# Split filler weights stored in a scratch by the first token group and loaded by the other three

**Trace summary.** One profiled execution on the slowest core, in us unless ns is written; L12 is line 12 of the kernel. 1 busy time (PEld: TensorE's weight loads), 2 busy tenths in 40 slices (PEclk: granted clock), 3 DMA queues, 4 the chain that ended last, 5 costly groups with the idle time before them and its releaser, 6 DMA issues.

```text
span 2928.5 us, 49821 instructions
## 1 busy us (share of the span) xinstructions
PE 2860.8 (98%) x20331; PEld 2366.0 (81%) x20331; DVE 1471.2 (50%) x2140; ACT 1017.3 (35%) x1859; POOL 1207.5 (41%) x1021
## 2 busy tenths in 40 slices
PE   6999999999999999999999999999999999999999
PEld 5888888888888888777777777777777777899887
DVE  8332221101046666656666666666666786444433
ACT  6541111111134444344444444444444564111221
POOL 5432331111145454455545555455555565444200
PEclk9999999999999999999999999999999999999999
DMA  7533342212355446754566555764457548656543
GB/s 240 202 139 119 132 130 64 79 69 71 126 190 176 157 152 194 263 176 158 170 227 243 175 168 179 245 219 166 137 178 216 173 138 250 205 148 224 165 151 108
DMA packets 393810, 492.24 MB, mean 168 GB/s; under 512 B 27664, under 2 KB 253584, under 8 KB 393200
## 3 DMA queue, kind: packets, MB, share of 16 engines
q1 hardware_dynamic: 359040, 378.53, 41.0%
q0 software_dynamic: 34544, 110.52, 10.2%
HBM read 365.38 MB, written 123.60 MB: 167 GB/s over the span
## 4 chain that ended last, share of the span: by engine, by line
PE 91%; DVE 4%; DMA 1%; issue 1%; ACT 1%; POOL 0%; SPq 0%; DVEq 0%; ACTq 0%; POOLq 0%
PE prj_bank L396 8%; PE prj_bank L394 8%; PE prj_bank L395 8%; PE stk_g_bank L879 7%; PE stk_g_bank L881 7%; PE stk_g_bank L880 7%; PE stk_turn_bank L953 5%; PE stk_z L926 5%; PE stk_o_bank L970 5%; PE stk_z L908 4%; PE out_y L2122 3%; PE out_y L2123 3%; PE out_y L2124 3%; PE stk_o_bank L979 2%; PE stk_z L939 2%
## 5 line engine op out<-in xcount | busy, mean ns | idle before, releaser
L1191 POOL TENSOR_TENSOR stk_beta<-stk_beta,stk_left 128x1024 f32<-128x1024 f32 (+4 forms) x160 | 275.9, 1724 | 533.9 <-DVE stk_left L1093 533.9
L394 PE MATMUL prj_bank<-hidden_hi,w_hi 128*128 128x512 f32 (+2 forms) x1200 | 432.7, 361 | 0.0
L396 PE MATMUL prj_bank<-hidden_hi,w_lo 128*128 128x512 f32 (+2 forms) x1200 | 429.0, 358 | 0.0
L395 PE MATMUL prj_bank<-hidden_lo,w_hi 128*128 128x512 f32 (+2 forms) x1200 | 428.6, 357 | 0.0
L879 PE MATMUL stk_g_bank<-hidden_hi,w_hi 128*128 128x512 f32 (+2 forms) x1088 | 408.3, 375 | 1.5 <-ACT stk_g_out L1015 1.3
L881 PE MATMUL stk_g_bank<-hidden_hi,w_lo 128*128 128x512 f32 (+2 forms) x1088 | 391.9, 360 | 0.0
L880 PE MATMUL stk_g_bank<-hidden_lo,w_hi 128*128 128x512 f32 (+2 forms) x1088 | 390.7, 359 | 0.0
L1176 POOL TENSOR_TENSOR w_lo<-w_raw,w_hi 128x1024 fp32r<-128x1024 f32 x110 | 273.9, 2490 | 27.3 <-ACT w_hi L1022 25.5
L1093 DVE TENSOR_TENSOR_SCAN stk_left<-stk_rest,stk_left 128x513 f32<-128x513 f32 x192 | 257.6, 1382 | 7.7 <-ACT stk_rest L1038 7.6
L396 PEld LDWEIGHTS prj_bank<-hidden_hi,w_lo 128*128 128x128 f32 x1200 | 226.0, 188 | 28.5
L395 PEld LDWEIGHTS prj_bank<-hidden_lo,w_hi 128*128 128x128 f32 x1200 | 226.2, 189 | 27.5
(11 more groups left out here) (278 smaller groups left out, 5422.1 us busy)
## 6 DMA issues: line engine op xcount, KB each, us to landing
w_raw<-in_w_in SPq DMA_DIRECT2D x142, 512.0 KB, 3.8
stk_kd<-in_cache_sb_k SPq DMA_DIRECT2D x64, 1024.0 KB, 5.6
stk_vd<-in_cache_sb_v SPq DMA_DIRECT2D x64, 1024.0 KB, 7.7
scratch_zT<-stk_g_out POOLq DMA_DIRECT2D x84, 256.0 KB, 2.5
out_gate<-scratch_zT SPq DMA_DIRECT2D x24, 768.0 KB, 5.0
scratch_zT<-prj_z POOLq DMA_DIRECT2D x36, 256.0 KB, 2.3
out_u_raw<-scratch_uT SPq DMA_DIRECT2D x9, 1024.0 KB, 10.4
nrm_x<-in_x_prompt SPq DMA_DIRECT2D x16, 512.0 KB, 3.8
```

Source lines behind the costliest of these rows:

```text
L394: pe.matmul(out, w_hi[u][:, k, :], hi[:, k, :], start=k == 0, stop=False)
L395: pe.matmul(out, w_hi[u][:, k, :], lo[:, k, :], start=False, stop=False)
L396: last = pe.matmul(out, w_lo[u][:, k, :], hi[:, k, :], start=False, stop=k == KC - 1)
L1191: pool.tensor_tensor(bt, bt, left[prompts.index(n) % 2][:, :, 1:keys + 1], ALU.mult).then_inc(a_done, 1)
```

**Starting point.**

| | before |
|---|---|
| time, median of 3 runs | 2931.59 us (2928.33 to 2932.55) |
| profiled execution, its own time | 2930.27 us |
| span of the profiled execution | 2928.5 us |
| TensorE busy | 2860.8 us (98%) |
| VectorE busy | 1471.2 us (50%) |
| GpSimd busy | 1207.5 us (41%) |
| ScalarE busy | 1017.3 us (35%) |
| moved by DMA | 492.24 MB, 168 GB/s mean |

**Computes.**

```python
z = rmsnorm(x, g) @ w_in          # 1024 -> 7424 columns
qa, ka, va, ga, qb, kb, vb, gb, qc, gc, gm = split(z)
# stick-breaking attention B (q/k/v 8x64), also against a cache of 4096 rows for the 8 requests
s = einsum('bqhd,bshd->bhqs', qb, kb) * d ** -0.5
suffix = reversed exclusive cumsum of log_sigmoid(-s) over causal keys
ob = einsum('bhqs,bshd->bqhd', where(causal, exp(log_sigmoid(s) + suffix), 0), vb)
# later: gate = sigmoid(gm), 3 x 1024 columns; qc, 512 columns, feeds the memory attention
```

**Change tried.** In the first token group each chunk is loaded raw and split as before, and GpSimd then also stores both parts into a DRAM scratch `w_split`. In the other three groups SyncE loads the two parts straight into `w_hi` and `w_lo`, after the matmuls that used that buffer pair last and after the store of the chunk; ScalarE and GpSimd have no split there. A split chunk of those groups is requested one chunk later than a raw one was, since it goes into the pair that the matmuls read.

```diff
@@ -694,6 +694,7 @@
         o_added, o_taken, gated = (m.sem(x) for x in ("o_added", "o_taken", "gated"))
         od_stored = m.sem("od_stored")
         w_loaded, w_hi_done, w_lo_done = m.sem("w_loaded"), m.sem("w_hi_done"), m.sem("w_lo_done")
+        w_stored, split_loaded = ([m.sem(f"{n}{u}") for u in (0, 1)] for n in ("w_stored", "split_loaded"))
         g_summed, g_emptied, g_stored, g_halved = (m.sem(x) for x in ("g_summed", "g_emptied", "g_stored", "g_halved"))
         lead_stored = [m.sem(f"lead_stored{i}") for i in range(4)]
         slab_loaded = [m.sem(f"slab_loaded{k}") for k in range(KC // 2)]
@@ -782,9 +783,16 @@
                 sp.dma_start(kn[a][:, :, :], d["zT"][KB:KB + 4, :, first:first + DT].rearrange("c p n -> p c n")).then_inc(qd_loaded[a], 16)
 
             def load_w(x):
-                c = filler[x % GC_N]
-                wait(sp, w_lo_done, x - 2)
-                sp.dma_start(w_raw[:, :, :], w_in[:, :, c * P:c * P + P]).then_inc(w_loaded, 16)
+
+                if x < GC_N:
+                    wait(sp, w_lo_done, x - 2)
+                    sp.dma_start(w_raw[:, :, :], w_in[:, :, filler[x] * P:filler[x] * P + P]).then_inc(w_loaded, 16)
+                    return
+                sp.wait_ge(g_summed, w_last[x - 2] + 1)
+                for u in (0, 1):
+                    sp.wait_ge(w_stored[u], 32 * (GC_N // 2) if x >= GC_N + 2 else 32 * ((x - 2) // 2 + 1) if u == x % 2 else 32)
+                for part, dst in enumerate((w_hi[x % 2], w_lo[x % 2])):
+                    sp.dma_start(f32(dst[:, :, :]).rearrange("p k n -> p (k n)"), d["w_split"][part, x % GC_N, :, :]).then_inc(split_loaded[x % 2], 16)
 
             def load_hidden(v, k0):
                 if k0 == 0:
@@ -835,13 +843,17 @@
             load_new(0, 1)
             for x in range(5, 3 + sum(p < LEAD for p in w_last)):
                 load_w(x)
-            for s in range(N + LAG_O):
+            for s in range(N + LAG_O + 1):
                 if s - 1 in half_at:
                     load_hidden(half_at[s - 1], 0)
                 if s - 1 in ended_at and ended_at[s - 1] in turn_over:
                     load_hidden(turn_over.index(ended_at[s - 1]) + 1, KC // 2)
-                if s - 1 in ended_at and ended_at[s - 1] in w_last and w_last.index(ended_at[s - 1]) + 3 < WN:
-                    load_w(w_last.index(ended_at[s - 1]) + 3)
+                if s - 1 in ended_at and ended_at[s - 1] in w_last:
+                    x = w_last.index(ended_at[s - 1])
+                    if x + 3 < GC_N:
+                        load_w(x + 3)
+                    if GC_N <= x + 2 < WN:
+                        load_w(x + 2)
                 if s < N:
                     if s in last_of_batch and units[s][0] + 1 < ROUNDS:
                         load_new(units[s][0] + 1, units[s][2])
@@ -858,7 +870,7 @@
                     load_early()
                 if n - 2 in last_of_tile and units[n - 2][2] % 4 == 3 and 4 * units[n - 2][0] + units[n - 2][2] // 4 + 2 < 16:
                     load_gate(4 * units[n - 2][0] + units[n - 2][2] // 4 + 2)
-            assert len(rest_of_gates) == KEEP and all(w_last.index(p) + 3 >= WN for p in range(rest_of_gates[0][0], GN) if p in w_last)
+            assert len(rest_of_gates) == KEEP and all(w_last.index(p) + 2 >= WN for p in range(rest_of_gates[0][0], GN) if p in w_last)
 
         @block.tensor
         def _(pe):
@@ -868,7 +880,10 @@
                 if k0 == 0:
                     if x < 2:
                         pe.wait_ge(prj["w_lo_done"], prj["chunks"] - 1 + x)
-                    wait(pe, w_lo_done, x - 1)
+                    if x < GC_N:
+                        wait(pe, w_lo_done, x - 1)
+                    else:
+                        pe.wait_ge(split_loaded[x % 2], 32 * ((x - GC_N) // 2 + 1))
                     if p >= 1 and bank_before(p) >= 0:
                         pe.wait_ge(g_emptied, bank_before(p) + 1)
                 out = bank_of(p)[:, 0:w]
@@ -1019,11 +1034,12 @@
                     act.wait_ge(prj["w_loaded"], prj["raw_loaded"])
                 wait(act, w_loaded, 16 * (x - 2))
                 act.wait_ge(g_summed, w_last[x - 2] + 1)
+                act.wait_ge(w_stored[x % 2], 32 * (x // 2))
                 act.activation(w_hi[x % 2][:, :, :], w_raw[:, :, :], ACT.Copy).then_inc(w_hi_done, 1)
 
             def after_piece(p):
                 empty(p)
-                if p in w_last and w_last.index(p) + 2 < WN:
+                if p in w_last and w_last.index(p) + 2 < GC_N:
                     round_w(w_last.index(p) + 2)
 
             def sigmoids(n):
@@ -1175,11 +1191,18 @@
                 pool.wait_ge(w_hi_done, x - 1)
                 pool.tensor_tensor(w_lo[x % 2][:, :, :], w_raw[:, :, :], f32(w_hi[x % 2][:, :, :]), ALU.subtract).then_inc(w_lo_done, 1)
 
+            def store_split(x):
+                for part, src in enumerate((w_hi[x % 2], w_lo[x % 2])):
+                    pool.dma_start(d["w_split"][part, x, :, :], f32(src[:, :, :]).rearrange("p k n -> p (k n)")).then_inc(w_stored[x % 2], 16)
+
             def after_piece(p):
                 store_gates(p)
-                if p in w_last and w_last.index(p) + 2 < WN:
+                if p in w_last and w_last.index(p) + 2 < GC_N:
+                    x = w_last.index(p) + 2
                     pool.wait_ge(g_summed, p + 1)
-                    rest_w(w_last.index(p) + 2)
+                    rest_w(x)
+                    pool.wait_ge(w_lo_done, x - 1)
+                    store_split(x)
 
             def multiply(n):
                 r, kind, a, b = units[n]
@@ -1205,6 +1228,9 @@
                     pool.wait_ge(gated, 4 * x + 4)
                     pool.dma_start(d["uT"][4 + r, :, 512 * (x % 4):512 * (x % 4) + 512], gate[x % 2][:, :]).then_inc(u_stored[x % 2], 16)
 
+            pool.wait_ge(prj["w_lo_done"], prj["chunks"])
+            store_split(0)
+            store_split(1)
             for p in range(LEAD):
                 after_piece(p)
             pool.wait_ge(masks, 3)
@@ -2160,6 +2186,7 @@
     scratch("od", [DB, P, P])
     scratch("hid", [2, 3, KC, P, 512])
     scratch("qk_split", [2, 8, P, SEQ])
+    scratch("w_split", [2, 28, P, KC * P])
     with ExitStack() as top:
         block = top.enter_context(nc.Block())
 
```

**Effect.** Slower: a run takes 0.74% more time than it did.

After the change the kernel takes 2949.52 us (median of 4 runs, 2945.75 to 2952.57), against 2929.96 us of the kernel before beside it: the ratio is 1.0074, 95% interval 1.0062 to 1.0087. It is 19.6 us slower. The profiled execution took 2947.82 us, its span is 2946.0 us.

The account below looks back on a forecast made before the run. The prediction took TensorE to set the time, busy for 1289.68 of 1300 us. About 2 us back from lighter engines and 4 us lost to waits gave 2933 us, range 2921 to 2949 us.

Parts of the forecast that it names:

- the term for waits: Split loads of the later groups and stores of the first: waits of 0 to 8 us in all, about 4 us lost.
- The rows from which it took TensorE's idle time: Over 1300 us of the stage TensorE is busy for 1289.68 us, leaving at most 10.3 us to give back.
- TensorE's clock: Over the same 1300 us of the stage, TensorE's granted clock was read as 1.00.
- The strongest way to a slower kernel: Later groups: a third of 84 loads 1 us late behind cache blocks, 28 us lost, 2960 us; slower overall had chance 0.31.
- the 6 us that the prediction allowed for both: Later groups: a chunk's two 512 KB halves land together in about 6 us, 12 to 14 us behind a cache block.
- The 13 us that the prediction read: Later groups: at least 13 us between one chunk's end and the next but one's start, so nearly all loads land in time.
- The gain: Later groups: without rounding and subtraction for 84 chunks, lighter engines shorten a few attention waits, 0 to 4 us, about 2 back.

**Why the prediction was wrong.**

The main cause of the outcome: the 28 MB of split stores in the first group slow the other transfers on the path there, and TensorE waits. With these stores alone added to the kernel before, it took 2953.44 us against 2928.04 us, 25.4 us more; with the new loads alone, 2924.05 us, 4.0 us less.

- The forecast was 2933 us, no change, with 2921 to 2949 us as its range; 2949.52 us was measured, a ratio of 1.0074 (1.0062 to 1.0087). The step that failed is the term for waits, put at 0 to 8 us "in all, the stores of the first group included"; the stores alone measured 25.4 us. They were counted in bytes and got no price of their own; what their traffic would hold up was not asked. The rows from which it took TensorE's idle time began at 900 us, but the stores begin at 800 us, and 10.6 of the 24.4 us that the first group lost were lost by 867 us. Filler pieces pass through one output buffer, and ScalarE waits for its store to land before it empties the next piece. That wait went from 54.1 us in 12 times to 105.6 us in 21 times, and the 192 KB gate store landed in 5.7 us instead of 4.3. TensorE's own wait for ScalarE's emptying went from 1.3 us in all to 12.3 us: in the kernel before most of ScalarE's waits had ended in time, and the later landings used up that room.

- How much goes through that buffer: with a second output buffer the kernel after took 2934.27 us and the kernel before 2922.62 us, so the change still cost 11.7 us instead of 19.6, and some 8 us go through the single buffer. In the middle of the group, from 859 to 1176 us of the kernel before, the stores cost 9.3 us with one buffer and nothing with two. The rest has other ways. At the entry of the stage, 821 to 859 us, 10.6 us are lost, and 11.3 us with the second buffer: ScalarE waits 8.4 us for a raw weight chunk (4.3 us before), and TensorE 4.5 us for ScalarE. At the group's end, where the second buffer was not in use, 4.5 us go, with a wait of TensorE of 3.6 us (1.4 us before) for a cache block that landed 13.75 us after its issue (11.57 us before). That the stores cause these two follows from the kernel with the stores alone added, whose ScalarE empties the group's last piece 21.8 us behind the kernel before, as against 21.9 us in the kernel after. Which of the stores delay the raw chunk was not settled: leaving out those of the first two chunks left its wait at 8.6 us.

- Part of the loss is TensorE's clock, which the forecast read as 1.00 and put no price on. At the entry the granted clock is 0.86 where it was 1.00 before; so for part of that stretch TensorE ran at 1.2 instead of 2.4 GHz, and the same matmuls kept it busy for 37.87 us instead of 33.08. At the group's end it is 0.93, and they took 44.22 us instead of 41.90. These are 7.1 us of the 24.4 us that the first group lost; 16.2 us are idle time. The longest waits of its weight loads at the entry, just before the clock fell, were 4.79 and 3.78 us. The page "TensorE: Matmul & The Clock Gate" of the Trainium skill, section "HAM oscillation — how this bites in real kernels", says that idle gaps from waiting on transfers bring the slower clock. The rows of this case agree, with 0.86 after these two gaps, though TensorE itself waited for ScalarE and only ScalarE for a transfer.

- The strongest way to a slower kernel was named as split loads that come late behind cache blocks, 2960 us. The direction came true, the mechanism did not. In the other groups the halves landed in 4.0 and 5.2 us (medians), near the 6 us that the prediction allowed for both, though the DMA share rose from 0.74 to 0.88 in one 100 us stretch, and from 1250 to 2200 us no wait of TensorE ends with a split load. The 13 us that the prediction read from the end of one chunk to the start of the next but one were enough.

- The gain was sized rightly, at the upper end of its range: 0 to 4 us for lighter engines, and 4.0 us measured with the loads alone (2924.05 against 2928.04 us). About 200 us of GpSimd's work went, and TensorE's idle time from 1250 to 2200 us fell from 5.5 to 2.9 us.

- A first explanation after the result also fell: that the gate store stands behind the split stores in one queue. With the split stores issued by ScalarE into another queue the kernel took 2948.8 us and the gate stores landed in 6.1 us, though they also followed the split stores more closely there, by some 3.5 us instead of 6. The page "DMA: Bandwidth & Descriptors" of the Trainium skill, section "Issuing engines are not separate DMA queues", says that transfers started by different engines run on the same 16 DMA engines and interleave; this run agrees, with 6.1 us in separate queues and 5.7 us in one.

**What to carry to other kernels.**

When a change adds transfers, don't only ask whether they themselves land in time. List the short transfers already in that stretch for which a compute engine waits, above all those of a single buffer, and price each at a later landing; where a wait only just ended in time before, a later landing can go straight to the end. Read the rows from where the new transfers begin, not only from where the change is meant to pay. A store that is needed much later still competes with all that is needed now.

**What the runs showed that was not expected.**

- In the later groups the gate stores landed in 5.3 us instead of 2.5 (medians of 84), and 5.3 us with the split loads alone too, so these delay them; it cost nothing. Pieces are 512 columns wide there and come further apart (79 gate stores in 950 us, against 49 in 410 us); that this is the reason was not tested. A larger delay than the one in the first group, from 4.3 to 5.7 us, was free here.
- The second buffer helps the kernel before too: 2922.62 against 2926.64 us. 54.1 us of ScalarE's waits, for which the list shows only 1.3 us of TensorE's waits, were still worth 4.0 us.
- Leaving out two of the 28 chunks' stores gave no gain at all, 2954.3 us, with a spread from 2944.0 to 2955.82 us in 4 executions that is wider than that of the kernel before (2923.84 to 2931.51 us in 13).
